# One ring of weight blocks in TensorE's order, and decode rows in column groups, in the expert stage of a decoder layer

### What is the reference?

```python
N_EXPERTS, TOP_K, D_MODEL, D_FF = 32, 4, 1024, 1024
# router: the four best of 32 experts of each token, gates by softmax of the four
def expert_block(args):
    xb, e = args
    hb = (xb @ w_gate_up[e] + b_gate_up[e]).astype(f32)       # w_gate_up[e]: 1024 x 2048
    glu = jnp.minimum(hb[:, :D_FF], SWIGLU_LIMIT)
    lin = jnp.clip(hb[:, D_FF:], -SWIGLU_LIMIT, SWIGLU_LIMIT)
    act = (glu * jax.nn.sigmoid(SWIGLU_ALPHA * glu) * (lin + 1.0)).astype(xb.dtype)
    return act @ w_down[e] + b_down[e]                        # w_down[e]: 1024 x 1024
# x += sum over a token's experts of gate * expert_block;  y = rmsnorm(x, final_norm_w)
```

### Which lines change?

The 16 slots of 1 MB become one ring. Loads are issued in the order in which TensorE uses the blocks (`CHUNKS`), and each waits only for the use, counted by one semaphore (`m_use`), of the block 16 places before. On TensorE down of expert b-1 is split in two pieces that stand between pieces of gate/up of expert b; combine of b-2 stands ahead of gate/up of b. Decode rows are kept as four column pieces of 256 in four groups of 32 partitions (`Xd`, `hd`, `WNd`), and their products go to four column groups; the biases use row groups of 32. Before the first expert, gate/up is cut in pieces between the other products. A square root on ScalarE is called ahead of the last combine.

```diff
+CHUNKS = [("gate_up", 0, k) for k in range(KT)]
+for b in range(1, NE):
+    CHUNKS += ([("gate_up", b, k) for k in range(4)] + [("down", b - 1, k) for k in range(2)]
+               + [("gate_up", b, k) for k in range(4, 6)] + [("down", b - 1, k) for k in range(2, 4)]
+               + [("gate_up", b, k) for k in range(6, 8)])
+CHUNKS += [("down", NE - 1, k) for k in range(4)]
+RING = 16
...
+            def load_next(first, last):
+                for i in range(first, last):
+                    kind, b, k = CHUNKS[i]
+                    if i >= RING:
+                        sp.wait_ge(m_use, i - RING + 1)
+                    load_chunk(kind, b, k, i % RING)
+                    if i >= RING + 2 and kind == "gate_up" and k == 3:
+                        load_bias(b, b)
...
-            for b in range(1, NE):
-                load_gate_up(b, b)
-                load_bias(b, b)
-                if b >= 2:
-                    load_down(b, b, b % 2, 4 * b - 8)
+            load_next(RING, len(CHUNKS))
...
             def biases():
...
+                for c in range(2):
                     for g in range(2):
-                        t = pe.matmul(homes[c][g][0:r, :], ZT[:, P * c:P * c + r], bd[:, 512 * g:512 * g + 512],
-                                      start=True, stop=True)
+                        rows = slice(NE * (2 * c + g), NE * (2 * c + g) + NE)
+                        t = pe.matmul(homes[c][g][:, :], ZT[rows, P * c:P * c + P], bd[rows, :], start=True, stop=True)
...
             turn_x(0)
-            for n in range(4, 6):
-                residual_rows(n)
+            pe.wait_ge(s_hrev, 6)
+            pe.wait_ge(s_tab, 2)
+            gate_up(0, range(0, 2))
+            residual_decode()
...
+            gate_up(0, range(2, 5))
             gather(1)
-            pe.wait_ge(s_xaev, 6)
-            pe.wait_ge(s_tab, 2)
-            gate_up(0)
+            gate_up(0, range(5, 7))
             turn_x(1)
+            gate_up(0, range(7, 8))
             for b in range(1, NE):
-                added(b - 1)
-                gate_up(b)
+                if b >= 2:
+                    combine(b - 2, b)
+                else:
+                    biases()
+                gate_up(b, range(0, 2))
                 turn_act(b - 1)
-                if b >= 2:
-                    turn_c(b - 2)
+                gate_up(b, range(2, 4))
+                down(b - 1, range(0, 2))
+                gate_up(b, range(4, 6))
+                down(b - 1, range(2, 4))
                 if b + 1 < NE:
                     gather(b + 1)
-                if b >= 2:
-                    combine(b - 2, b - 1, min(b + 1, NE - 1), b)
-                else:
-                    biases()
+                gate_up(b, range(6, 7))
                 if b + 1 < NE:
                     turn_x(b + 1)
-                down(b - 1, (b - 1) % 2, 16 * ((b - 1) // 2) + 16)
-            added(NE - 1)
+                turn_c(b - 1)
+                gate_up(b, range(7, 8))
+            combine(NE - 2, NE - 1)
             turn_act(NE - 1)
-            turn_c(NE - 2)
-            combine(NE - 2, NE - 1, NE - 1, NE - 1)
-            down(NE - 1, 1, 16 * (NE // 2))
-            added(NE)
+            down(NE - 1)
             turn_c(NE - 1)
-            combine(NE - 1, NE - 1, NE - 1, NE - 1)
+            combine(NE - 1, NE - 1)
...
             def accumulate(n):
 
-                for c, r in TILES:
+                for c in range(2):
                     after(dve, m_cb, 3, n, c + 1)
                     after(dve, m_acc, 3, n)
                     for g in range(2):
-                        f = residual(c, r, 512 * g, 512 * g + 512)
-                        t = v.tensor_tensor(f, f, homes[c][g][0:r, :], ALU.add)
+                        f = X[:, c, 512 * g:512 * g + 512]
+                        t = v.tensor_tensor(f, f, homes[c][g][:, :], ALU.add)
                     t.then_inc(m_acc, 1)
+                after(dve, m_cb, 3, n, 3)
+                v.tensor_tensor(Xd[:, :], Xd[:, :], B[4][:, 0:256], ALU.add).then_inc(m_acc, 1)
...
             for b in range(1, NE):
-                activate(b)
-                if b + 2 < NE:
-                    onehot(b + 2, b + 2)
                 accumulate(b - 1)
+                if b + 1 < NE:
+                    onehot(b + 1, b + 1)
                 weighted(b - 1, b - 1, b - 1)
                 if b == 2:
                     extras()
+                activate(b)
```

More of the change, by code:

```diff
@@ L42 @@
 NEXTRA = (TOK * TOPK - NE) // SLOTS
+CHUNKS = [("gate_up", 0, k) for k in range(KT)]
[4 more added lines that the diff above has]
+CHUNKS += [("down", NE - 1, k) for k in range(4)]
+PLACE = {c: i for i, c in enumerate(CHUNKS)}
+RING = 16
 LOGG = [float(np.log1p(-np.exp2(np.float32(-5.0 - h)))) for h in range(RH)]
@@ L235, in build_layer @@
         ct0 = mb[0]
-        CT = mnew("CT", [P, TOK])
+        CT = mnew("CT", [P, 2 * P + 32])
         xw0 = mb[0]
@@ L247, in build_layer @@
         wr, br = at("wr", wn0, [P, KT, NE]), at("br", wn0 + 1024, [P, NE])
-        X, Xd = at("X", ht0, [P, 2, D]), at("Xd", wn0, [NB, D])
-        bd = mnew("bd", [NE, D])
-        bgu, ZT = at("bgu", xr0 + 4096, [1, 2, 2, 512]), at("ZT", ed0, [NE, TOK])
+        X = at("X", ht0, [P, 2, D])
+        Xd, WNd, hd = [at(n, wn0 + 1024 * i, [P, 256]) for i, n in enumerate(("Xd", "WNd", "hd"))]
+        bd = mnew("bd", [P, 512])
+        bgu, ZT = at("bgu", xr0 + 4096, [1, 2, 2, 512]), at("ZT", ed0, [P, 2 * P + 32])
         sg, ac, acT, yb = [at(n, k0 + 4 * C_LVL + 2048 * i, [P, 512]) for i, n in enumerate(("sg", "ac", "acT", "yb"))]
-        gus = [at(f"gus{k}", wreg + 8192 * k, [P, 2 * D]) for k in range(KT)]
-        dns = [at(f"dns{k}", (wreg + 65536 if k < 4 else p0 - 32768) + 8192 * k, [P, 2, D]) for k in range(KT)]
+        ring = [at(f"ring{k}", (wreg + 65536 + 8192 * k, wreg + 32768 + 8192 * (k - 4), p0 + 8192 * (k - 8),
+                                wreg + 8192 * (k - 12))[k // 4], [P, 2 * D]) for k in range(RING)]
         B = [bank(i) for i in range(8)]
@@ L272, in bc, with half_rows @@
             return a.broadcast_to(shape)
-        def residual(c, r, first=0, last=D):
-            return X[0:r, c, first:last] if c < 2 else Xd[0:r, first:last]
+        def half_rows(f):
+            return f.rearrange("p (a n) -> p a n", a=2)
         def half(f, i):
@@ L365, in build_layer @@
         s_hr, s_hrev, s_xa, s_xaev = sem("s_hr"), sem("s_hrev"), sem("s_xa"), sem("s_xaev")
-        s_fss, s_frs, s_h = sem("s_fss"), sem("s_frs"), sem("s_h")
+        s_fss, s_frs, s_h, s_fsum, s_xz = [sem(n) for n in ("s_fss", "s_frs", "s_h", "s_fsum", "s_xz")]
         s_lg, s_ex, s_exd, s_sel, s_pos, s_tab, s_ext, s_bdn = [sem(n) for n in (
@@ L370, in build_layer @@
         s_zg, s_zt, s_ztev = sem("s_zg"), sem("s_zt"), sem("s_ztev")
[L371 to L377, removed]
+        m_w = [sem(f"m_w{k}") for k in range(RING)]
+        m_use = sem("m_use")
+        (m_bgu, m_bb, m_O, m_Ow, m_gx, m_gxev, m_tx, m_txev, m_b1, m_b2, m_glu, m_lin, m_lin2, m_sig,
+         m_act, m_ta, m_taev, m_yev, m_tc, m_tcev, m_cb, m_acc) = [sem(n) for n in (
+             "m_bgu", "m_bb", "m_O", "m_Ow", "m_gx", "m_gxev", "m_tx", "m_txev", "m_b1", "m_b2",
+             "m_glu", "m_lin", "m_lin2", "m_sig", "m_act", "m_ta", "m_taev", "m_yev", "m_tc", "m_tcev", "m_cb", "m_acc")]
         s_fin = sem("s_fin")
@@ L385, in after, with arrived, used @@
             eng.wait_ge(s, b * per + plus)
+        def arrived(eng, kind, b, k):
+            if isinstance(b, int):
+                i = PLACE[kind, b, k]
+                eng.wait_ge(m_w[i % RING], 16 * (i // RING + 1))
+                return ring[i % RING]
+            i = k if kind == "gate_up" else KT + k
+            after(eng, m_w[i], 16, b, 16 * (NE * 12 // RING + 1 - NE))
+            return ring[i]
+        def used(eng, kind, b):
+            if isinstance(b, int):
+                if b >= 0:
+                    eng.wait_ge(m_use, PLACE[kind, b, KT - 1 if kind == "gate_up" else 3] + 1)
+                return
+            after(eng, m_use, 12, b, KT if kind == "gate_up" else 12)
         def extra_blocks(eng, body):
@@ L514, in expert, with load_chunk @@
                 return table[0][bass.ds(e, 1)].rearrange("a n m -> (a n) m")
[L516 to L519, removed]
+            def load_chunk(kind, e, k, slot):
+                if kind == "gate_up":
+                    sp.dma_start(ring[slot][:, :], expert(d["w_gate_up"], e)[P * k:P * k + P, :]).then_inc(m_w[slot], 16)
+                else:
+                    sp.dma_start(half_rows(ring[slot][:, :]), expert(d["w_down"], e)[2 * P * k:2 * P * k + 2 * P, :].rearrange(
+                        "(a p) n -> p a n", p=P)).then_inc(m_w[slot], 16)
             def load_bias(b, e):
@@ L524, in load_bias @@
                     "o (t g n) -> o g t n", t=2, g=2)).then_inc(m_bgu, 16)
[L526 to L533, removed]
+            def load_next(first, last):
```

(194 more changed lines are left out.)

8 lines of the change are left out of this document (5 added, 3 removed).

### Where does the old version spend its time?

One profiled execution on the slowest core, in us unless ns is written; L12 is line 12 of the kernel. 1 busy time (PEld: TensorE's weight loads), 2 busy tenths in 40 slices (PEclk: granted clock), 3 DMA queues, 4 the chain that ended last, 5 costly groups with the idle time before them and its releaser, 6 DMA issues.

```text
span 1518.5 us, 17635 instructions
## 1 busy us (share of the span) xinstructions
PE 1426.2 (94%) x7230; PEld 690.4 (45%) x7230; DVE 509.3 (34%) x1127; ACT 247.0 (16%) x456; POOL 141.6 (9%) x120
## 2 busy tenths in 40 slices
PE   7998998999999989999999999999999999999996
PEld 6787996448788623333333233233332332233222
DVE  5677534131402212832322242224222422242225
ACT  3342252002210310110110111011101110111012
POOL 1134011010000011001000100010001000100010
PEclk9999999999999998999999999999999999999998
DMA  6513045933546968999999999999999999999991
GB/s 203 211 58 105 35 141 167 292 140 125 181 153 255 357 246 336 417 418 415 417 417 418 415 417 419 417 415 417 418 417 415 416 418 418 415 417 418 417 412 68
DMA packets 129927, 480.46 MB, mean 316 GB/s; under 512 B 16841, under 2 KB 37593, under 8 KB 96777
## 3 DMA queue, kind: packets, MB, share of 16 engines
q1 hardware_dynamic: 129268, 478.68, 79.8%
q0 software_dynamic: 96, 0.33, 0.1%
q10 hardware_dynamic: 480, 0.29, 0.1%
HBM read 468.20 MB, written 11.26 MB: 316 GB/s over the span
## 4 chain that ended last, share of the span: by engine, by line
PE 44%; DMA 41%; SPq 5%; issue 5%; DVE 3%; ACT 1%; POOL 0%; DVEq 0%; ACTq 0%; POOLq 0%
DMA gus<-in_w_gate_up 39%; PE bank L1136 11%; PE bank L647 5%; PE bank L1155 4%; SPq L519 4%; PE bank L1019 4%; PE bank L889 3%; PE bank L620 3%; PE bank L1042 2%; PE bank L635 2%; PE bank L1114 2%; PE bank L1180 2%; DMA Ssg<-in_state_gdn 1%; DVE Ssg L1942 1%; SPq L457 1%
## 5 line engine op out<-in xcount | busy, mean ns | idle before, releaser
L1136 PE MATMUL bank<-gus,xT 128*64 128x512 f32 x2048 | 462.3, 598 | 39.6 <-DMA gus<-in_w_gate_up 37.2
L1136 PEld LDWEIGHTS bank<-gus,xT 128*64 128x64 f32 x2048 | 140.5, 137 | 355.5 <-issue 242.0
L2165 DVE TENSOR_TENSOR glu<-bank,bgb 128x512 f32<-128x512 f32 x32 | 22.1, 691 | 654.5 <-issue 419.1
L1155 PE MATMUL bank<-dns,acT 128*64 128x512 f32 x1024 | 229.2, 600 | 0.0
L1662 POOL PARTITION_BROADCAST bgb<-bgu x32 | 41.6, 1298 | 1042.1 <-DMA bgu<-in_b_gate_up 841.9
L1155 PEld LDWEIGHTS bank<-dns,acT 128*64 128x64 f32 x1024 | 71.2, 138 | 136.8 <-issue 136.8
L647 PE MATMUL bank<-HT,wslot 128*128 128x264 f32 x512 | 119.3, 388 | 0.0
L647 PEld LDWEIGHTS bank<-HT,wslot 128*128 128x128 f32 x512 | 95.3, 190 | 19.6 <-issue 4.6
L1114 PE MATMUL bank<-hrow,O 128*64 128x512 f32 (+1 forms) x384 | 95.4, 615 | 3.5 <-DVE O L2106 3.5
L1520 ACT COPY acT<-bank 128x512 f32<-128x512 f32 x32 | 18.8, 586 | 480.9 <-PE bank L1145 480.9
L1180 PE MATMUL bank<-yb,CT 64*128 64x512 f32 (+1 forms) x384 | 94.5, 607 | 1.7 <-ACT CT L1525 1.6
(11 more groups left out here) (390 smaller groups left out, 1193.4 us busy)
## 6 DMA issues: line engine op xcount, KB each, us to landing
gus<-in_w_gate_up SPq DMA_DIRECT2D x256, 1024.0 KB, 20.6
dns<-in_w_down SPq DMA_DIRECT2D x128, 1024.0 KB, 22.2
wslot<-in_w_in SPq DMA_DIRECT2D x17, 2048.0 KB, 7.9
out<-Ssg SPq DMA_DIRECT2D x8, 512.0 KB, 6.1
Ssr<-in_state_ret SPq DMA_DIRECT2D x4, 1024.0 KB, 11.0
out<-Ssr SPq DMA_DIRECT2D x4, 1024.0 KB, 8.8
wslot<-in_w_branch_b SPq DMA_DIRECT2D x2, 2048.0 KB, 8.4
wslot<-in_w_branch_a SPq DMA_DIRECT2D x2, 2048.0 KB, 8.3
```

The source lines that it names most:

```text
L1136: t = pe.matmul(B[part][64 * g:64 * g + 64, :], block_of(xT, k), gus[k][:, D * part + 512 * g:D * part + 512 * g + 512], start=(k == 0), s ...
L1155: t = pe.matmul(B[2][64 * g:64 * g + 64, :], block_of(acT, k), dns[4 * u + k // 2][:, k % 2, 512 * g:512 * g + 512], start=(k == 0), stop= ...
```

### How long did it take before?

| | before |
|---|---|
| time, median of 3 runs | 1520.24 us (1518.2 to 1521.64) |
| the profiled execution's own time | 1520.41 us |
| its span | 1518.5 us |
| TensorE busy | 1426.2 us (94%) |
| VectorE, ScalarE, GpSimd busy | 509.3, 247.0, 141.6 us |
| moved by DMA | 480.46 MB, mean 316 GB/s |

### What happened to the run time?

New time over old: 0.996, so close to no change.

The changed kernel takes 1515.15 us (median of 6 runs, 1511.69 to 1515.86), the kernel before 1520.58 us in six runs beside it; the ratio is 0.996, 95% interval [0.9948, 0.9973]. That is faster by 5.4 us, where 19 were forecast. The profiled execution took 1511.69 us, 3.5 us less than the median; a profile of a longer execution further down shows where such a difference lies.

A forecast was written before the change was run, and what follows sets the result against it. The prediction took DMA to bound the expert stage, so only the stream's ends could give time: 1520.2 minus 7.6 (start), 9.3 (end) and 1.7 (final norm) is about 1501 us, between 1494 and 1509 us.

The forecast's parts named there:

- the start of the expert stage: Start of the expert stage's load stream: earlier loads and a removed pause, less new gaps, together give 7.6 us.
- DMA bounds the middle, 30.4 us for an expert: Middle of the expert stage: bytes stay, so some 30.4 us per expert stays; cheaper decode products fall into TensorE's slack.
- The stream goes on 3.2 us earlier: Stage start: gate/up begins before decode residual, gate transposes and second gather, so loads continue about 3.2 us earlier.
- The old pause of 6.9 us goes, with 2.5 us of new gaps: Early expert stage: ring and row-group biases remove about 6.9 us of lost DMA; 2.5 us allowed while TensorE catches up.
- The end, 27.3 us down to 18: Last gate/up block to last combine: one down product is already done, so 27.3 us becomes 18, giving 9.3 us.
- The last norm, 1.7 us less: Final norm: the 1.28 us table load moves ahead and decode rows get shorter, giving 1.7 us.
- The slower side: Experts: waiting for blocks in order halves TensorE's clock, about 28 us more per expert so worked, about 1530 us; slower: chance 0.04.

### Why the forecast of 1501 us missed

**The main cause.** The forecast gave 7.6 us to the start of the expert stage, 9.3 to its end and 1.7 to the last norm (which makes 1501.6 us); in the profiled execution they came out as 1.2 us lost, 10.2 won and 0.3 lost. The change gains some 8 to 10 us behind the last gate/up block and gives a part back at the start of the expert stage, where a new pause of about 8 us takes the place of the old one of 7. SyncE's queue is served in order. The load of expert 1's bias row stood there ahead of six weight loads and waited 12.2 us for the one bias buffer; for 8.2 us between 552 and 562 us no data moved, while slots came free one after the other. With the bias rows of experts 1 and 2 loaded six and five blocks later, and nothing else changed, the pause was gone and the kernel took 1507.66 us, 7.5 less than the changed kernel's 1515.15.

**DMA bounds the middle, 30.4 us for an expert: right.** 417 GB/s and a share of 1.02 before and after, and the cheaper products (TensorE busy 1411.0 us in all instead of 1426.2) bought nothing there.

**The stream goes on 3.2 us earlier: wrong.** Gate/up did begin earlier (539.34, in another execution 541.64, before 543.25). But the next block was issued only at 546.03, before at 545.23, because the bias row of expert 0, which waits for the decode residual, stands ahead of it in the queue. The forecast looked at when a slot comes free and not at what stands in the queue before the load. Putting the two loads first, on top of the later bias row, gained nothing inside the stage (the kernel took 1505.71 us, not clear of 1507.66): the stretch from the first to the last gate/up block stayed at 933 us, and TensorE then stood for 2.9 us ahead of expert 1's gate/up, until just after GpSimd's late first spread; the trace names no releaser there.

**The old pause of 6.9 us goes, with 2.5 us of new gaps: the step that failed.** The old pause did go: 1.03 of DMA share at 590 to 595 us, and the bias products, 9.22 us at half clock before, took 1.14 and 0.63 us at full clock. The new gap was 8.2 us. The forecast charged it to TensorE's pace, which the run with the later bias row shows to be no limit. So the whole start, forecast as 7.6 us won, came out as 1.2 us lost by the end of the last gate/up block (1478.77 before, 1480.01 after; 1483.27 in a longer execution).

**The end, 27.3 us down to 18: right.** It measured 17.1 us in the profiled execution and 18.8 in a longer one. With the old order on TensorE for the last expert alone it was 22.7 us and the kernel took 1520.08 us, the time of before; of the 8.0 us between its profiled execution and that of the changed kernel 5.6 lie there, and 2.4 ahead, because TensorE then asked for the last blocks in another order than they were loaded. Not forecast was that TensorE's pauses there, 1.0 and 2.3 us, were mostly followed by a lower clock: the last down took 7.1 us in one execution of the changed kernel and 8.8 in another, and 9.9 and 10.1 us in the two kernels with later bias rows. As far as two profiles show it, this and a front part that moved by 2.3 us between them make the profiled execution, 8.7 us shorter than before, better than the median, 5.4.

**The last norm, 1.7 us less: wrong.** It took 12.7 us after and 12.4 before. The decode rows got shorter (0.48 us for the last product instead of 1.27), but the square root's table was loaded three times over: early, then another table ahead of the squares, then the root's again at 1501.32, where it costs 1.28 us as before. The squares needed no table of their own, as those at 1502.82 ran on the root's. The Trainium skill, "ScalarE activation tables: per-element evaluation and per-set limits", section "Table sets in the compiler and the runtime", says that the table loads are placed block by block of the program. The trace agrees: the conditional loop of extra expert blocks lies between the early root and the norm, and behind it comes a fresh load (1495.35). What the shorter rows gave went elsewhere: VectorE was done 9.4 us behind the last combine instead of 10.2, but the decode rows, now in four pieces, left in four stores that took SyncE 1.69 us to issue, so the last issue ended 1.7 us behind VectorE instead of 0.4.

**The slower side, a clock that falls to half because TensorE waits for each block: did not come.** TensorE waits about 0.6 us for each of a few blocks per expert, and its clock stays at 1.00 from 560 us until the last expert.

### What carries over to other kernels?

A queue that feeds the bottleneck must not hold a small load that waits for a slow consumer: put it where its wait has long ended, as the run with the later bias rows did; a buffer of its own should do the same, but no run tried it. When a change moves loads, list for each what stands ahead of it in its queue and when that is released, before counting slots. Where a stage is bound by transfers, look for time at its two ends only; there, ordering the products so that the last block to arrive is followed by as little work as possible was worth more than all the TensorE work saved in the middle.

### What did the runs show of the hardware?

GpSimd's first spread of a bias row began 11.1 us after the row's load was issued (545.23 to 556.37), 8.4 in the kernel before, 12.7 with the bias rows of experts 1 and 2 loaded later and 14.8 with two blocks loaded ahead of it besides, and the trace names no releaser; the second began 2.2 us after its issue. The Trainium skill, "GPSIMD Engine Reference", section "2.1 Instruction dispatch", says that the first call of a freshly loaded routine pays about 6 us more, with no instruction in the profile. Such a time could be a part of each gap, but the gaps differ by 6.4 us among these kernels, so it is not all of them; no run measured it alone.

Pauses of TensorE of 1.03 and about 2.3 us, a short transpose between them, were followed once by a clock of 1.00 and three times by one of 0.5 to 0.6 (last down 7.09 us against 8.78, 9.92 and 10.05); the same idle time does not always end alike. After 5.64 us of waiting a gate/up block took 3.68 us instead of 1.94; after 3.19 us of waiting, one in the same execution took 1.94.
